# Three changes at the block boundaries: first-half embedding products placed inside the boundary, residual sums kept in PSUM, two tiles' scale and bias placed behind the gate's first sums

**Profiler page.** One profiled execution on the slowest core, in us unless ns is written; L12 is line 12 of the kernel. 1 busy time (PEld: TensorE's weight loads), 2 busy tenths in 40 slices (PEclk: granted clock), 3 DMA queues, 4 the chain that ended last, 5 costly groups with the idle time before them and its releaser, 6 DMA issues.

```text
span 2028.4 us, 24690 instructions
## 1 busy us (share of the span) xinstructions
PE 1973.6 (97%) x9261; PEld 1636.5 (81%) x9261; DVE 871.5 (43%) x1217; ACT 314.4 (15%) x599; POOL 1275.3 (63%) x831
## 2 busy tenths in 40 slices
PE   9989999999999999999999999999999999999998
PEld 8778878888887878888788888877887778888886
DVE  3368182243339510472732443386368840000234
ACT  1248120000003100362300000033111130000001
POOL 5488576667775557775566677755453456666675
PEclk9999999999999999999999999999999899999999
DMA  6410333333332323212233333322222123333332
GB/s 212 124 42 1 94 98 99 94 100 97 93 116 71 94 84 95 68 56 74 73 117 100 93 94 103 93 88 89 75 74 63 58 88 93 99 98 93 95 102 73
DMA packets 53410, 181.32 MB, mean 89 GB/s; under 512 B 6552, under 2 KB 9290, under 8 KB 53210
## 3 DMA queue, kind: packets, MB, share of 16 engines
q1 hardware_dynamic: 46512, 165.17, 26.3%
q10 hardware_dynamic: 6826, 15.11, 2.3%
HBM read 176.56 MB, written 3.70 MB: 89 GB/s over the span
## 4 chain that ended last, share of the span: by engine, by line
PE 85%; DVE 9%; POOL 3%; ACT 1%; issue 1%; DMA 0%; POOLq 0%; DVEq 0%
PE PS L588 83%; PE PS L747 1%; DVE X L1382 1%; POOL WL L488 1%; DVE STL L1637 1%; POOL AQL L494 1%; POOL AKL L494 1%; DVE X L1483 0%; DVE OT L1666 0%; PE PS L815 0%; DVE X L1365 0%; POOL PB L517 0%; POOL WH L485 0%; DVE PTL L1309 0%; ACT PTH L1800 0%
## 5 line engine op out<-in xcount | busy, mean ns | idle before, releaser
L488 POOL TENSOR_TENSOR WL<-RW,WH 128x1024 fp32r<-128x1024 f32 x303 | 767.8, 2534 | 25.3
L485 POOL TENSOR_SCALAR WH<-RW 128x1024 fp32r<-128x1024 f32 x303 | 354.2, 1169 | 673.8 <-PE PS L588 650.8
L588 PE MATMUL PS<-XTH,WH 128*128 128x512 f32 x1168 | 457.6, 392 | 2.9 <-DVE XTL L1415 1.9
L588 PE MATMUL PS<-XTL,WH 128*128 128x512 f32 x1168 | 455.4, 390 | 0.0
L588 PE MATMUL PS<-XTH,WL 128*128 128x512 f32 x1168 | 455.1, 390 | 0.0
L588 PE MATMUL PS<-WL,HSH 128*128 128x512 f32 x688 | 267.6, 390 | 2.1 <-POOL WL L488 2.1
L588 PE MATMUL PS<-WH,HSL 128*128 128x512 f32 x688 | 267.7, 389 | 0.0
L588 PE MATMUL PS<-WH,HSH 128*128 128x512 f32 x688 | 267.6, 389 | 0.0
L588 PEld LDWEIGHTS PS<-XTH,WH 128*128 128x128 f32 x1168 | 219.7, 188 | 51.2 <-DVE XTL L1415 3.9
L588 PEld LDWEIGHTS PS<-XTH,WL 128*128 128x128 f32 x1168 | 219.7, 188 | 46.0
L588 PEld LDWEIGHTS PS<-XTL,WH 128*128 128x128 f32 x1168 | 219.7, 188 | 44.3
(11 more groups left out here) (313 smaller groups left out, 2339.5 us busy)
## 6 DMA issues: line engine op xcount, KB each, us to landing
RW<-stream SPq DMA_DIRECT2D x303, 512.0 KB, 3.6
BC<-gate_rows SPq DMA_DIRECT2D x16, 256.0 KB, 3.3
G<-gain_rows ACTq DMA_DIRECT2D x5, 512.0 KB, 3.9
XS<-xt ACTq DMA_DIRECT2D x4, 512.0 KB, 8.2
X<-x ACTq DMA_DIRECT2D x1, 2048.0 KB, 10.7
G<-bias_vecs ACTq DMA_DIRECT2D x4, 512.0 KB, 5.7
out<-X SPq DMA_DIRECT2D x4, 512.0 KB, 2.6
bias_rows<-QM ACTq DMA_DIRECT2D x1, 1536.0 KB, 6.9
```

The costliest lines, as they stand in the source:

```text
L485: pool.tensor_scalar(WH[:, j % WS, :], RW[:, j % RAW, :], 1.0, 1.0, ALU.mult, ALU.mult).then_inc(hi_split, 1)
L488: pool.tensor_tensor(WL[:, j % WS, :], RW[:, j % RAW, :], WH[:, j % WS, :].bitcast(F32), ALU.subtract).then_inc(lo_split, 1)
L588: return pe.matmul(o, a, b, start=start, stop=stop)
```

**Old kernel.**

| what | value |
|---|---|
| device time, median of 3 runs | 2030.5 us (2030.24 to 2031.71) |
| the profiled execution's own time | 2030.17 us |
| its span | 2028.4 us |
| granted TensorE clock, mean | 0.993 of full |
| PE busy | 1973.6 us (97%) |
| DVE, ACT, POOL busy | 871.5, 314.4, 1275.3 us |
| chain that ended last, by engine | PE 85%, DVE 9%, POOL 3%, ACT 1% |

**Task.**

```python
def first_block(...):                       # 512 tokens, D_MODEL 1024, D_PLE 256
    for i in range(2):
        m = _even_mixer(x, ...) if i % 2 == 0 else _odd_mixer(x, ...)
        x = _layer_norm(DN_ALPHA * x + m, ln1_g[i], ln1_b[i])
        x = _layer_norm(DN_ALPHA * x + _sq_relu_mlp(x, w_up[i], w_down[i]), ln2_g[i], ln2_b[i])
        gate = jax.nn.sigmoid(x @ ple_w_gate[i] + ple_b_gate[i])
        x = x + gate * (p[i] @ ple_w_proj[i])
    return x

def second_block(x, ...):                   # rms norm, gated linear attention + convolution, gated MLP
    ...
    return rmsnorm(x, norm_f_g)
```

**Change tried.**

- `embedding` on PE: the first half's embedding products (24, into banks 0 to 3) go into `boundary(1)` and `boundary(4)`: tile 0 between the transposes of tiles 2 and 3, tiles 1 to 3 after those of tile 3. Their chunk now comes before the gate's chunks in the stream. Both halves of the gate's sums use banks 4 to 7, the second half's embedding products banks 0 to 3.
- The upper part EH is made by ACT during the down product, and EL by DVE before the first residual.
- In the layer norms the residual sums stay in PSUM; ACT's squares and DVE's centring read them there, and the fillers use other banks and waits.
- Of the token-wise scale and bias (`affine`), tiles 2 and 3 instead of tile 3 alone come after the first gate sums.
- A filler group is added in the first attention and one in the gated linear attention.

```diff
@@ attend (PE) @@
                 for h in range(first, last + 1):
+                    if h == 1:
+                        occupy(7, 7)
@@ boundary (PE) @@
-            def boundary(b):
+            def boundary(b, embed=None):
                 if kind and not add:
                     pe.wait_ge(emb_z, 16)
-                    occupy(0, 18)
+                    occupy(4, 18)
                 for t in range(T):
                     if kind and add and t >= 2:
-                        pe.wait_ge(var_ready, 4 * n + t + 1)
-                        occupy(2 * t, 8 if t == 2 else 2)
+                        if kind == "rms":
+                            pe.wait_ge(var_ready, 4 * n + t + 1)
+                            occupy(2 * t, 8 if t == 2 else 2)
+                        elif not embed or t == 2:
+                            pe.wait_ge(yt_copied, 5 * b + 1)
+                            occupy(0, 7 if t == 2 else 2)
...
+                    if not add and t == 1:
+                        pe.wait_ge(emb_x, 16 if kind else 8)
...
                     x.then_inc(x_turned, 1)
-                pe.wait_ge(yt_copied, 5 * b + 2)
-                occupy(0, 9)
+                    if embed and t == 2:
+                        pe.wait_ge(yt_copied, 5 * b + 1)
+                        embed(0)
+                if embed:
+                    embed(1)
+                    pe.wait_ge(yt_copied, 5 * b + 2)
+                    embed(2)
+                    embed(3)
+                    pe.wait_ge(yt_copied, 5 * b + 5)
+                else:
+                    pe.wait_ge(yt_copied, 5 * b + 2)
+                    occupy(0, 9)
@@ embedding (PE) @@
-            def embedding(c, layer, new):
-                for half in range(2):
-                    c0 = c + 5 * half
-                    tokens(c0, 0, new=0 if half else new, freed=8 * layer if half else None)
...
+            def embed_tile(c, layer, half, t):
+                if t == 0:
                     if half:
                         pe.wait_ge(emb_x, 8 * layer + 4)
                     else:
                         pe.wait_ge(emb_ready, layer + 1)
-                    chunk(c0 + 4)
...
+                    chunk(c)
+                ts = slice(t * P, (t + 1) * P)
+                for k in range(PLE_K):
+                    w = slice(UNIT * k, UNIT * (k + 1))
+                    x = mm3(PS[:, t, :], EH[:, k, ts], EL[:, k, ts],
+                            WH[:, c % WS, w], WL[:, c % WS, w], k == 0, k == 1)
+                x.then_inc(emb_tile, 1)
+                if t == T - 1:
                     pe.wait_ge(emb_tile, 8 * layer + 4 * half + 4)
                     pe.sem_inc(chunk_used, 1)
+            def embedding(c, layer, new):
+                tokens(c + 1, 4, new=new)
+                tokens(c + 5, 4, freed=8 * layer)
+                for t in range(T):
+                    embed_tile(c + 9, layer, 1, t)
@@ gated linear attention, f (PE) @@
                 turn_output(t)
-                if t < 2:
+                if t < T - 1:
                     occupy(4, 11)
@@ boundary (DVE) @@
-                            own(ve.scalar_tensor_tensor(X[:, t, :], X[:, t, :], a, PSF[:, D * t:D * (t + 1)],
-                                                        M, A, accum_out=MV[:, t, 0:1]))
+                            sums = PSF[:, D * t:D * (t + 1)]
+                            own(ve.scalar_tensor_tensor(sums, X[:, t, :], a, sums, M, A,
+                                                        accum_out=MV[:, t, 0:1]))
...
-                        ve.tensor_scalar(x, x, MV[:, t, 0:1], scale_t, A, M).then_inc(done, 1)
+                        ve.tensor_scalar(x, PSF[:, D * t:D * (t + 1)], MV[:, t, 0:1], scale_t,
+                                         A, M).then_inc(done, 1)
...
+                if embedding_layer is not None:
+                    ve.wait_ge(emb_hi, embedding_layer + 1)
+                    ve.tensor_tensor(EL[:, :, :], ER[:, :, :], EH[:, :, :].bitcast(F32), SUB).then_inc(emb_ready, 1)
                 if kind:
                     ... (residual and scale of the four tiles)
-                if embedding_layer is not None:
-                    ve.wait_ge(gate_landed, 32 * (embedding_layer + 1))
-                    own(ve.tensor_copy(EH[:, :, :], ER[:, :, :]))
-                    ve.tensor_tensor(EL[:, :, :], ER[:, :, :], EH[:, :, :].bitcast(F32), SUB).then_inc(emb_ready, 1)
...
-                    for t in range(T if embedding_layer is None else T - 1):
+                    for t in range(T if embedding_layer is None else T - 2):
                         affine(n, t)
@@ embedding (DVE) @@
-                    ve.wait_ge(chunk_used, c + 5 * half + 4)
+                    ve.wait_ge(chunk_used, c + 4 * half + 5)
                     for t in range(T):
-                        ve.tensor_tensor(SG[:, t, :], PS[:, t, :], BG[:, w], A).then_inc(emb_z, 1)
+                        ve.tensor_tensor(SG[:, t, :], PS[:, 4 + t, :], BG[:, w], A).then_inc(emb_z, 1)
                     if half == 0:
+                        affine(BOUND[b][2], T - 2)
                         affine(BOUND[b][2], T - 1)
...
-                        ve.tensor_tensor(SG[:, t, :], SG[:, t, :], PS[:, 4 + t, :], M).then_inc(emb_x, 1)
+                        ve.tensor_tensor(SG[:, t, :], SG[:, t, :], PS[:, t, :], M).then_inc(emb_x, 1)
@@ boundary, embedding_inputs (ACT) @@
-                        own(act.activation(YN[:, t, :], X[:, t, :], F.Square, bias=MV[:, t, 0:1],
-                                           accum_out=MV[:, t, 1:2]))
+                        own(act.activation(YN[:, t, :], PSF[:, D * t:D * (t + 1)], F.Square,
+                                           bias=MV[:, t, 0:1], accum_out=MV[:, t, 1:2]))
...
+                act.wait_ge(gate_landed, 32 * (layer + 1))
+                act.copy(EH[:, :, :], ER[:, :, :]).then_inc(emb_hi, 1)
...
-            embedding_inputs(0, 32)
+            embedding_inputs(0, 10)
...
-            embedding_inputs(1, 64)
+            embedding_inputs(1, 42)
```

More of the change, by code:

```diff
@@ L404, in program @@
         hs_ready = sem("hidden_ready")
+        emb_hi = sem("emb_hi")
         emb_ready = sem("emb_ready")
@@ L992, in _ @@
             block_end(0, "out0", "up0", "down0", 8, 0, 32, 0)
-            boundary(1)
+            boundary(1, lambda t: embed_tile(FIRST["ple0"], 0, 0, t))
             embedding(FIRST["ple0"], 0, 3)
@@ L1049, in _ @@
             block_end(3, "out1", "up1", "down1", 8, 8, 32, 32)
-            boundary(4)
+            boundary(4, lambda t: embed_tile(FIRST["ple1"], 1, 0, t))
             embedding(FIRST["ple1"], 1, 6)
@@ L2027, in dense @@
             w = slice(UNIT * half, UNIT * (half + 1))
-            out += [by_group(g[:, w]), by_group(e[:, w])]
+            out += [by_group(g[:, w]), by_group(e[:, w])] if half else [by_group(e[:, w]), by_group(g[:, w])]
         return out
```

**Outcome.** Run time stayed within half a per cent, down by 0.37%.

| | before | changed |
|---|---|---|
| device time, median of 6 runs | 2031.3 us (2030.24 to 2032.42) | 2023.66 us (2020.40 to 2025.68) |
| ratio | | 0.9963, 95% interval 0.9953 to 0.9973 |
| span of the profiled run | 2028.4 us | 2023.9 us |
| granted TensorE clock, mean | 0.993 | 0.995 |

The kernel is 7.6 us (0.37%) faster; 2016.5 us was forecast, with a range from 2012.0 to 2021.5. The profiled run (2025.68 us) is the slowest of the six, so its trace gains only 4.5 us. The other five runs have no trace; where traces of nearly the same kernel differ is told with the second experiment.

The account below looks back on a forecast made before the run. PE was taken to bound the kernel except at the boundaries. 6.0 us for each layer, 12 us in all, plus 2 us in the linear attention and about 0 elsewhere made 14 us: 2016.5 us, range 2012.0 to 2021.5.

Parts of the forecast that it names:

- The boundaries: At boundaries 1 and 4, ahead of the embedding stages: net 6.0 us saved for each layer, 12 us in all.
- 5.4 us a layer of products going into the wait: At boundaries 1 and 4: 24 real products fill PE's hole, so 5.4 us leave each embedding stage.
- an earlier gate: Behind boundaries 1 and 4: tiles 1 to 3 hold PE until about 625.0, so the gate starts only 0.2 us earlier.
- a clock that no longer falls: Behind the boundary: clock 0.88 over 14.8 us lost 1.8 us, of which about 1.4 us would be saved.
- the second half's wait for DVE: In the gate: both halves use banks 4 to 7, so the second waits for DVE's first SG addition, about 1.0 us lost.
- denser work: Ahead of the gate: denser PE work before the clock fall should save about 1.4 of the 1.8 us lost.
- Centring from PSUM: In the layer norms: tile 2's centring falls from 2.71 to about 1.2 us, tiles 0 and 1 get slower by 0.4 each.
- The filler in the linear attention: In the gated linear attention: added filler holds the clock, 0.67 over 13 us before (4.3 us lost), and saves 2 us.
- the next transposes wait for the gating that DVE ends at 1597.2: In the gated linear attention: DVE's gating end at 1597.2, against PE's 1599.25, limits the filler's gain to 2 us.
- The other fillers and boundaries: Boundaries 0 and 3, and the filler in the first attention, where POOL leads: about 0.

Follow-up runs that it names:

- the second experiment: The changed kernel without the seven added fillers in the first attention: 2021.38 us, ratio 0.9954.

**Why the prediction was wrong.**

**Outcome and main cause.** The kernel gained 7.6 us where 14 were forecast. The gain lies at the two boundaries ahead of the embedding stages, 6.4 and 6.3 us in the trace, and about 5 us of it are given back in the gated linear attention by one added group of eleven filler products: it makes PE faster there, PE frees a weight chunk sooner, and POOL's cut of the next chunk then meets DVE's gating, which takes 4.09 us instead of 1.14 and holds PE up. With that group alone taken out the kernel took 2018.1 us instead of 2023.7.

**The boundaries (forecast -12 us, trace -12.8 us).** The mechanism held, its division did not. The forecast had 5.4 us a layer of products going into the wait, 0.2 us for an earlier gate, 1.4 us for a clock that no longer falls, and 1.0 us lost on the second half's wait for DVE. The traces show the gate at the same place (361.15 us against 361.12 us behind the up stage's first product), the wait at 0.9 us, and the clock at 1.00 where it was 0.88 over 14.8 us, which gives back the whole 1.8 us. But what each part is worth was not seen in a sum that gave most to the 24 products: in the trace with these put back alone, all else as changed, 4.5 us a layer remained, and only 1.9 us were the move's. Of the 4.5 us, 2.6 are an earlier gate. What stood there before and is gone is DVE's making of the embedding's rounded parts (2.88 and 1.23 us) and the slow centring of tile 2 (2.71 us instead of 1.34); how the 2.6 us divide between these, and what the later scale and bias of two tiles adds, was not measured without the move. The other 1.8 us are the clock, which was full in that trace too. So the forecast's "denser work", read as the 24 products, was not needed to hold it there; what went together with the fall is PE's last wait ahead of the gate, 2.53 us before, 0.37 us with the products put back and 0.30 us with all of the change.

**Centring from PSUM.** Forecast: tile 2 from 2.71 to about 1.2 us, tiles 0 and 1 slower by 0.4. Measured: 1.34 us for each tile, so tile 2 gains 1.4 and tiles 0 and 1 lose 0.5 each (0.81 us before); tile 3 took 1.34 us before too. With the sums back in SBUF alone, the stage took 0.6 us more at each of the two boundaries. VectorE: DVE Perf Modes in the Trainium skill says, under Why PSUM operands drop a tier, that the faster mode needs both SBUF read ports, so a float32 operand in PSUM runs at the basic rate; the trace agrees, with 0.81 us from SBUF undisturbed and 1.34 us from PSUM.

**The filler in the linear attention (forecast -2 us, measured +3.4 us against the trace of before).** This is the step that failed: "the next transposes wait for the gating that DVE ends at 1597.2". The clock rose as forecast, but the end of the gating was taken as a fixed time. It held only while a slow PE kept its weight chunk: in the trace of before POOL is idle from the first last-state product to the transposes. With the clock up, PE used the chunk up sooner, POOL's cut of the next one started 0.35 us behind the start of DVE's gating, and the four gating operations took 4.09 us instead of 1.14. PE then waited 4.72 us, and behind the wait the clock was at half (1.2 of 2.4 GHz, products 0.43 us apart instead of 0.23). Three runs split it. Without the filler the linear attention took 238.1 us instead of 243.0, 4.9 us less. With further fillers inside PE's wait, which hold the clock and change nothing else, it took 240.7 us, 2.3 us less, and the gating was still 4.15 us: that is the clock's share. With nine further fillers ahead of the chunk, which free it 2 us later, the gating took 1.14 us again and the full 4.9 us came back (238.1 us, and 2019.1 us for the kernel), though PE had more to do: so the meeting of POOL and DVE causes all of it, the low clock included.

SBUF — State Buffer in the Trainium skill says, under SBUF: two separate sides, that GpSimd and a DVE operation with two SBUF inputs take the shared port pair exclusively, for a whole instruction. The trace agrees: of the last four gating operations the shortest took 0.35 us, one took 1.12 us beside the first part of the cut (1.17 us), and the longest 2.51 us beside the second part (2.34 us).

The trace of before had shown the sign too. The gating of the tile ahead, which ran beside a cut of POOL's, took 4.16 us there, and those of the first two tiles 2.83 us each; only the last one, with POOL idle, took 1.14 us. The forecast read the last alone:

```profile
1575.45 4.16 DVE L1666 SCALAR_TENSOR_TENSOR OT<-OT,ORS,GN 128x128 f32<-128x128 f32 x4
1575.85 1.13 POOL L485 TENSOR_SCALAR WH<-RW 128x1024 fp32r<-128x1024 f32 x1 [10.46 <-PE PS L588]
```

(Timeline of the kernel before: start, duration, engine, line, operation.)

**The other fillers and boundaries (forecast about 0).** Boundaries 0 and 3 lost 0.15 us each. Without the first attention's fillers alone the kernel took 2021.4 us instead of 2023.7, with intervals that overlap; its trace starts the first output projection at 209.64 us and kernels with them start it between 208.47 and 212.05, so a cost of these fillers is neither shown nor ruled out. What they prevent, a clock fall at 138 to 142 us, costs nothing where POOL leads: 208.35 us with that fall, 208.47 us without.

**What stays open.** The stages of the changed kernel sum to -9.0 us without the two attention stages (-12.5 at the four boundaries, rounded, and +3.4), and the median gained 7.6. Against the forecast of 14 us the linear attention is 5.4 us worse and the four boundaries 0.5 us better; 1.4 us remain. They fit clock falls in the two attention stages that come in some traces and not in others (up to 3.7 us and 1.7 us). The kernel before varies too, from 2028.06 to 2032.42 us in its 32 runs, but there is one trace of it, so whether the change makes these falls more frequent was not settled. Of the kernel with the 24 products put back only a run of the faster of its two groups (near 2024 and 2028 us) was traced, so the division into 4.5 and 1.9 us a layer is that of the traces.

**What to carry to other kernels.**

A busy-share or clock remedy also moves every release that hangs on the engine made faster: before an end time of another engine is put into the sum as fixed, look what the freed buffer will start, and beside which operation it will then run. Where a wait is filled with real work, cost first what the wait would be once its own chain is shortened, since the two gains do not add. A filler group is worth placing by what it delays as well as by the clock: nine products at one place won back what eleven at another had cost.

**What the runs showed of the hardware.**

- The granted clock fell after the same work in one run and not in another: at 122 us, with the same fillers behind the same wait of 2.3 us, in five of the eight traces (0.70 and 0.50 over 2 us each in the changed kernel, 1.00 before). By the clock of the 2 us stretches that fall cost about 1.7 us each time. TensorE: Matmul & The Clock Gate in the Trainium skill says, under What's actually happening, that the array knows two rates only; the products 0.43 and 0.23 us apart agree.
- The clock fell too where PE shows no idle time, in the second attention, right behind the forget gate's sums, which have few weight loads (0.86 us of PEld busy in 4 us). Four of the eight traces have this fall, the others run the same work at full clock. The changed kernel:

```profile
747.00:751.00 4.00, 4.00 (x11) 0.86 (x9) 0.00 (x0) 0.00 (x0) 3.13 (x2) 1.00 0.40 131
751.00:755.00 4.00, 4.00 (x27) 3.63 (x27) 0.81 (x2) 0.43 (x1) 0.26 (x1) 0.91 0.42 131
755.00:759.00 4.00, 4.00 (x13) 3.15 (x13) 0.00 (x0) 0.85 (x1) 0.00 (x0) 0.67 0.04 10
```
